# Attention on TensorE: scores and PV matmuls in pairs of units in place of one and one

### What is the reference?

```python
def row_block(r):
    rs = jnp.clip(r - kh // 2, 0, rows - kh)
    ...
    s = jnp.einsum('bqhd,biqjhd->bhqij', q_r, k_nb)
    ...
    s = s.astype(jnp.float32) * scale + bias.astype(jnp.float32)[None]
    p = jax.nn.softmax(s.reshape(B, H, GRID_W, kh * kw), axis=-1)
    ...
    return jnp.einsum('bhqij,biqjhd->bqhd', p, v_nb)
```

### What was edited?

PE's loop in the attention goes by two units: it issues the scores of both, and then the PV matmuls of the two units that lie PVLAG behind. PVLAG goes from 3 to 4. The other engines' programs are as before.

```diff
-PVLAG = 3
+PVLAG = 4
...
-                for u in range(8 * NTP + PVLAG):
-                    if u < 8 * NTP:
...
-                        if u >= 4:
-                            pe.wait_ge(a_P, s0 + u - 3)
-                        pe.matmul(bank(4 + u % 4)[:, 0:n], lhsT=kT[hs, h // 2, ch, 16 * r0:16 * r0 + 128],
...
-                    v = u - PVLAG
-                    if v >= 0:
...
-                        pe.wait_ge(a_P, s0 + v + 1)
-                        for ra, rb in pv_pieces(part, T):
...
-                        ins.then_inc(p_PV, 1)
+                for u2 in range(0, 8 * NTP + PVLAG, 2):
+                    for u in (u2, u2 + 1):
+                        if u < 8 * NTP:
...
+                            if u >= 4:
+                                pe.wait_ge(a_P, s0 + u - 3)
+                            pe.matmul(bank(4 + u % 4)[:, 0:n], lhsT=kT[hs, h // 2, ch, 16 * r0:16 * r0 + 128],
...
+                    for u in (u2, u2 + 1):
+                        v = u - PVLAG
+                        if v >= 0:
...
+                            pe.wait_ge(a_P, s0 + v + 1)
+                            for ra, rb in pv_pieces(part, T):
...
+                            ins.then_inc(p_PV, 1)
```

More of the change, by code:

```diff
@@ L750, in pe_program @@
                     ins.then_inc(p_hPV, 1)
-                for u in range(8 * NTP + PVLAG):
-                    if u < 8 * NTP:
[L753 to L759, removed]
-                        if u >= 4:
-                            pe.wait_ge(a_P, s0 + u - 3)
-                        pe.matmul(bank(4 + u % 4)[:, 0:n], lhsT=kT[hs, h // 2, ch, 16 * r0:16 * r0 + 128],
-                                  rhs=qv.rearrange("p (r x) -> p r x", x=64)[:, :, q0:q1], start=True,
-                                  stop=True).then_inc(p_S, 1)
-                    v = u - PVLAG
-                    if v >= 0:
-                        h, T, ch = v // NTP, v % NTP // 4, v % 4
-                        q0, q1 = CHUNK_Q[ch]
-                        lo = KT[part][T]['lo']
-                        pe.wait_ge(a_P, s0 + v + 1)
-                        for ra, rb in pv_pieces(part, T):
[L772 to L782, removed]
-                        ins.then_inc(p_PV, 1)
@@ new lines, in pe_program @@
+                for u2 in range(0, 8 * NTP + PVLAG, 2):
+                    for u in (u2, u2 + 1):
+                        if u < 8 * NTP:
+                            h, T, ch = u // NTP, u % NTP // 4, u % 4
+                            kt = KT[part][T]
+                            hs = slice(64 * (h % 2), 64 * (h % 2) + 64)
+                            q0, q1 = CHUNK_Q[ch]
+                            r0 = kt['kr0'] - KR0[part]
+                            n = (kt['hi'] - kt['lo']) * (q1 - q0)
+                            qv = qT[hs, h // 2, (kt['lo'] - QR0[part]) * 64:(kt['hi'] - QR0[part]) * 64]
+                            if u >= 4:
+                                pe.wait_ge(a_P, s0 + u - 3)
+                            pe.matmul(bank(4 + u % 4)[:, 0:n], lhsT=kT[hs, h // 2, ch, 16 * r0:16 * r0 + 128],
+                                      rhs=qv.rearrange("p (r x) -> p r x", x=64)[:, :, q0:q1], start=True,
+                                      stop=True).then_inc(p_S, 1)
+                    for u in (u2, u2 + 1):
+                        v = u - PVLAG
+                        if v >= 0:
+                            h, T, ch = v // NTP, v % NTP // 4, v % 4
+                            q0, q1 = CHUNK_Q[ch]
+                            lo = KT[part][T]['lo']
+                            pe.wait_ge(a_P, s0 + v + 1)
+                            for ra, rb in pv_pieces(part, T):
+                                b = ra // 8
+                                first = T == first_of_block(part, b) and ch == 0
+                                if first and h > 0:
+                                    pe.wait_ge(d_cat, c0_ + 4 * (h - 1) + b + 1)
+                                elif first and part == 1:
+                                    pe.wait_ge(d_hcat, 2)
+                                O = bank(b).rearrange("p (r x) -> p r x", x=64)
+                                ins = pe.matmul(O[:, ra - 8 * b:rb - 8 * b, q0:q1],
+                                                lhsT=vaug[:, 4 * T + ch, h // 2, 64 * (h % 2):64 * (h % 2) + 128],
+                                                rhs=PT[v % PTN][:, (ra - lo) * (q1 - q0):(rb - lo) * (q1 - q0)],
+                                                start=first, stop=False, skip_group_check=True)
+                            ins.then_inc(p_PV, 1)
```

### What did one profiled run look like?

One profiled execution on the slowest core, in us unless ns is written; L12 is line 12 of the kernel. 1 busy time (PEld: TensorE's weight loads), 2 busy tenths in 40 slices (PEclk: granted clock), 3 DMA queues, 4 the chain that ended last, 5 costly groups with the idle time before them and its releaser, 6 DMA issues.

```text
span 2008.0 us, 36636 instructions; the slowest of 8 cores (1985.6 to 2008.0 us)
## 1 busy us (share of the span) xinstructions
PE 1706.8 (85%) x11084; PEld 1026.0 (51%) x11084; DVE 1115.8 (56%) x2508; ACT 995.7 (50%) x2098; POOL 735.2 (37%) x722
## 2 busy tenths in 40 slices
PE   2419998876789999999947998888687999999998
PEld 1204542223467777777724554222245777777774
DVE  0003436653567777777723444666255777777774
ACT  0026656754555445444425664666364544554452
POOL 3233305315543333333453331520655333333333
PEclk9658995558899999999978999555798999999999
DMA  9972109529891101101462100950999310011011
GB/s 129 150 174 98 35 1 138 97 72 192 225 152 43 34 32 43 43 22 44 86 178 99 67 31 25 139 107 32 133 276 148 74 43 33 33 44 43 22 43 43
DMA packets 139320, 171.90 MB, mean 86 GB/s; under 512 B 98918, under 2 KB 99046, under 8 KB 137848
## 3 DMA queue, kind: packets, MB, share of 16 engines
q0 software_dynamic: 110432, 60.04, 24.8%
q1 hardware_dynamic: 28696, 109.52, 15.8%
HBM read 195.99 MB, written 33.57 MB: 114 GB/s over the span
## 4 chain that ended last, share of the span: by engine, by line
PE 64%; ACT 7%; POOL 7%; DVE 6%; issue 6%; DMA 6%; POOLq 3%; DVEq 1%; ACTq 0%; SPq 0%
PE ps L830 28%; PE ps L845 14%; PE ps L708 6%; PE ps L695 6%; POOLq L605 3%; PE ps L779 3%; PE ps L762 3%; DMA s_arena<-w_ada 3%; DMA x<-s_arena 3%; DVE s_arena L1229 2%; DVE ps L1146 2%; ACT s_arena L957 1%; PE ps L659 1%; POOL s_arena L1252 1%; ACT s_arena L971 1%
## 5 line engine op out<-in xcount | busy, mean ns | idle before, releaser
L830 PE MATMUL ps<-s_arena 128*128 128x258 bf16 x5632 | 682.9, 275 | 22.6 <-DVE s_arena L1212 16.2
L830 PEld LDWEIGHTS ps<-s_arena 128*128 128x128 bf16 x5632 | 550.6, 98 | 170.5 <-issue 25.8
L1326 POOL TENSOR_TENSOR s_arena<-s_arena 128x256 bf16<-128x256 f32 x352 | 256.8, 732 | 583.0 <-ACT s_arena L1015 550.8
L1209 DVE SCALAR_TENSOR_TENSOR s_arena<-ps,s_convw,s_arena 128x256 f32<-128x256 f32 x704 | 336.7, 478 | 195.4 <-ACT s_arena L1003 167.5
L1003 ACT ACTIVATE s_arena<-ps,s_convb,s_convw 128x256 f32<-128x256 f32 x352 | 198.7, 564 | 466.9 <-PE ps L830 466.8
L1212 DVE SCALAR_TENSOR_TENSOR s_arena<-ps,s_convw,s_arena 128x256 f32<-128x256 f32 x704 | 340.2, 483 | 75.2 <-DVE s_arena L1209 2.3
L845 PE MATMUL ps<-s_arena 128*128 128x512 bf16 x1408 | 366.8, 382 | 12.6 <-DVE s_arena L1229 7.6
L1007 ACT ACTIVATE s_arena<-ps,s_convb,s_convw 128x256 f32<-128x256 f32 x352 | 195.9, 557 | 16.9 <-POOL s_arena L1326 16.9
L845 PEld LDWEIGHTS ps<-s_arena 128*128 128x128 bf16 x1408 | 135.1, 98 | 126.9 <-issue 35.5
L779 PE MATMUL ps<-s_arena 128*128 128x192 bf16 (+5 forms) x576 | 137.7, 336 | 51.8 <-ACT s_arena L957 39.9
L957 ACT ACTIVATE s_arena<-ps 128x360 bf16<-128x360 f32 (+7 forms) x288 | 129.0, 466 | 90.0 <-DVE ps L1146 84.7
(11 more groups left out here) (81 smaller groups left out, 1451.0 us busy)
## 6 DMA issues: line engine op xcount, KB each, us to landing
s_arena<-w_up POOLq DMA_DIRECT2D x88, 256.0 KB, 15.6
s_arena<-xs SPq DMA_DIRECT2D x37, 512.0 KB, 5.2
s_arena<-xp SPq DMA_DIRECT2D x32, 512.0 KB, 5.9
x<-s_arena SPq DMA_DIRECT2D x32, 512.0 KB, 7.9
s_arena<-x SPq DMA_DIRECT2D x32, 512.0 KB, 3.3
s_arena<-w_ada POOLq DMA_DIRECT2D x48, 256.0 KB, 12.6
s_arena<-w_down POOLq DMA_DIRECT2D x44, 256.0 KB, 32.5
s_arena<-rpbT SPq DMA_DIRECT2D x8, 1160.0 KB, 6.8
```

Source lines behind the costliest of these rows:

```text
L830: ins = pe.matmul(bank(2 * st_ + which)[:, 0:258], lhsT=wup_u[j][:, kc, which * 128:(which + 1) * 128], rhs=h2T[:, kc, grp * 256:grp * 256 ...
L1209: dve.scalar_tensor_tensor(out=buf, in0=bank(2 * st_ + w)[:, 0:256], scalar=cw[:, ch, 0:1], in1=buf, op0=ALU.mult, op1=ALU.add).then_inc(d ...
L1326: pool.tensor_tensor(out=G[:, k % GSLOTS, :], in0=cv[st_], in1=sg[st_], op=ALU.mult).then_inc(g_G, 1)
```

### How fast was the old version?

| what | value |
|---|---|
| time, median of 3 runs | 2004.43 us (2001.93 to 2004.65) |
| the profiled execution: time, span of its slowest core | 2009.61 us, 2008.0 us |
| spans of the eight cores | 1985.6 to 2008.0 us |
| PE, DVE, ACT busy over the span | 85%, 56%, 50% |
| attention, scores: first start in part 0, last start in part 1 | 303.5 us, 1405.1 us |
| scores L762 | 288 matmuls, 135.4 us busy |
| PV L779 | 576 matmuls, 137.7 us busy |
| bias L1146, exponential L957 | 150.8 us and 129.0 us busy |

### Faster or slower?

New time over old: 0.9937, so faster.

The kernel with the change takes 1994.03 us (median of 5 runs) against 2004.43 us: the ratio is 0.9937, with a 95% interval of 0.9913 to 0.9962, so it is faster by 12.6 us (7.6 to 17.4). In some executions cores of one die run at a lower granted clock, so the ratio counts only executions without that (three of the five after), and as the profiled execution of after has two such cores, its rows are taken from core 5 on the other die. Rows of before that stand beside them come from core 5 too, unless a group is named.

The account below looks back on a forecast made before the run. The prediction took no engine as full, PE and DVE/ACT alternately holding the attention stages. Zero from moving scores, 4 to 5 us from joints and perhaps 1 us from shorter queues went with a forecast of 1999 us, range 1984 to 2011.

Parts of the forecast that it names:

- No engine is full, and PE and the pair of DVE and ACT wait for each other: Attention stages: PE busy about 80%, DVE and ACT 63 to 75%; PE waits after block closings, DVE waits for PE between.
- Moving the scores ahead of PV groups: PE's attention order: scores go one or two PV groups ahead, but PE is held one group earlier; taken as zero.
- shorter queues of scores for DVE: DVE's scores in the attention stages: shorter queues were to add perhaps 1 us of gain.
- The joint from score to PV: PE in attention: score to PV about 0.05 to 0.07 us dearer; half of 288 go, 7 to 10 us of PE time.
- About half of the joints' time arrives: Attention stages: about half the joints' saving lies where PE is last, so 4 to 5 us.
- The way to the other side: Where ACT and DVE set the pace, a stuck PV group costs 0.51 us at say 20 of 64 closings: 2014 us; slower 0.25.

### Why was the prediction right on the side and half short in size?

The change made the kernel 12.6 us faster (ratio 0.9937, 0.9913 to 0.9962), and 11.3 us of that are the two attention stages, from 299.6 to 288.3 us. Two causes make it up. The larger is the lag, by how many units the PV matmuls follow their scores: with it at 4 in place of 3 and nothing else changed, score and PV still one and one, the stages take 292.7 us, 6.9 us less. The pairs add 4.4 us to that, and they do it by joints, the places where a matmul on 64 rows (a score) and one on 128 rows (PV) follow each other: the pairs have half as many.

- *No engine is full, and PE and the pair of DVE and ACT wait for each other.* Right. The fewer joints take 36 us of PE time away and shorten the stages by 4.4 us; over the whole change PE's stalls grow by 19 us. With DVE's product of a closed block put two units later, which removes one such hold, the stages fell from 288.3 to 253.1 us.
- *Moving the scores ahead of PV groups (the PV matmuls of one unit) is worth zero, since PE is held one PV group earlier too; shorter queues of scores for DVE add perhaps 1 us.* This step failed, and it is the main one: it was worth 6.9 us. At a lag of 3 the PV group of unit u-3 and the score of unit u+1 wait for the same exponential, so with the longer lag alone PE has done the same work as before when it stops. What differs is only what it does first when the exponential comes. Before, it did the PV group for 0.5 us, and then the score, for which DVE idled up to 0.60 us at such a place. With the longer lag the score goes first. DVE's wait for scores fell from 28.3 to 16.6 us by that alone and to 9.7 us with the pairs. In the pairs PE is indeed held one PV group earlier at the second score of a pair, where 42.8 of its 61.5 us of waits for ACT ahead of scores lie, and the gain is there all the same.
- *The joint from score to PV is 0.05 to 0.07 us dearer, 7 to 10 us of PE time in all.* Right mechanism, too small by about four times. The prediction spread the 0.22 us of a PV group evenly over its three joints; in the medians two of them cost nothing and the one back to a score 0.14 us. Score to PV costs 0.111 us. The change takes away 142 of each, 36 us. With each score taken over all 128 rows in the old order both joints fall to 0.00 us, so it is the change of rows that costs. The Trainium skill, page TensorEngine Tiling (Array Packing), section Key Properties, says that changing the tiling mode drains TensorE; the trace agrees as far as it goes, with 0.111 and 0.140 us at 1.2 GHz, but it shows the time and not what TensorE does in it.
- *About half of the joints' time arrives, 4 to 5 us.* The product came out right by luck, by two errors that cancel: 36 us in place of 7 to 10, and an eighth in place of a half. PE's stalls grew from 68 to 87 us.
- *The way to the other side, a ready PV group stuck behind a waiting score.* It did not show as a loss. Without dear joints, with scores over all 128 rows, the pairs took 282.8 us and one and one at the same lag 281.7 us, so about 1.1 us, as much as the cores of one run differ there; the granted clock was partly higher in those two kernels, which leaves that number soft.

### What carries over to other kernels?

When two instructions of one engine wait for the same event, put first the one whose result another engine is short of. Here a score ahead of a PV group gave 6.9 us with no work removed, and the row to look for is the other engine's wait right after a stall. Group matmuls that use the same number of rows, but price what it brings by who waits for whom: 36 us of PE time were 4.4 us of the two stages, and 8.3 us once DVE's product was put two units later and held up the biases less.

### What did the runs show of the hardware?

- In the kernel before, a matmul on 128 rows after one on 64 rows cost 0.111 us beyond its predecessor's columns, the other way round 0.14 us; joints of one kind cost -0.03 to 0.00 us before and after, all at 1.2 GHz. At a change of rows the weight load's record starts 0.004 us ahead of its own matmul, at joints of one kind 0.09 to 0.21 us ahead (medians of the kinds before, after and with all rows in the old order, where PE did not stall; after a stall it is 0.03 us).
- With scores over 128 rows the granted clock rose to 0.60 in a window of 50 us in which PE was busy 62% of the time, while it stayed at 0.50 in a window of 50 us with scores over 64 rows and PE busy 78%. What decides it was not tried.
